# One-hot products of a block moved behind its second float32 product, and their sums copied in runs of four words

**Profile.** The page is one execution under the profiler, slowest core; times in us unless marked ns, Lnnn a source line. Parts: engine busy times, 40 slices in busy tenths (PEclk is TensorE's granted clock), DMA queues, the critical chain, the costliest instruction groups (busy, mean ns, idle before and its releaser), DMA issues. The chain is left out here.

```text
span 3259.0 us, 50760 instructions
## 1 busy us (share of the span) xinstructions
PE 3114.5 (96%) x17340; PEld 2833.0 (87%) x17340; DVE 2664.6 (82%) x4848; ACT 1094.7 (34%) x1462; POOL 1076.0 (33%) x840
## 2 busy tenths in 40 slices
PE   7999998996989999999999999799999999999998
PEld 7999977996989999999999999688888888888877
DVE  5444543898989999999999986699999999999954
ACT  5545532111322222355555522222222222222242
POOL 1111110110255445444444463333343343333300
PEclk9999998998999999999999999899999999999999
DMA  3211141111699999999999998899999999999911
GB/s 119 62 56 49 47 145 39 44 37 39 221 319 287 286 288 289 295 320 328 328 323 321 328 351 304 330 370 344 362 347 361 345 357 351 357 351 359 336 47 59
DMA packets 405709, 806.62 MB, mean 248 GB/s; under 512 B 36192, under 2 KB 260080, under 8 KB 398192
## 3 DMA queue, kind: packets, MB, share of 16 engines
q0 software_dynamic: 110592, 402.70, 36.2%
q1 hardware_dynamic: 273136, 302.08, 28.2%
q10 hardware_dynamic: 21888, 100.67, 7.8%
HBM read 690.84 MB, written 114.50 MB: 247 GB/s over the span
## 5 line engine op out<-in xcount | busy, mean ns | idle before, releaser
L1501 POOL DMA_INDIRECT h<-in_peer_u,ga_rows x384 | 557.1, 1451 | 642.5 <-DVE ea_acc L1957 467.9
L157 PE MATMUL ea_pa<-x_rest_hi,ea_uhi 128*128 128x384 f32 x2048 | 698.4, 341 | 55.2 <-DVE ea_ulo L1822 53.0
L159 PE MATMUL ea_pa<-x_rest_hi,ea_ulo 128*128 128x384 f32 x2048 | 687.8, 336 | 0.0
L158 PE MATMUL ea_pa<-x_rest_lo,ea_uhi 128*128 128x384 f32 x2048 | 687.0, 335 | 0.0
L1501 POOL DMA_INDIRECT eo_ring<-in_peer_v,ga_rows x384 | 406.4, 1058 | 683.2 <-DVE h L2267 626.1
L2267 DVE SCALAR_TENSOR_TENSOR h<-eo_ring,eo_share,h 128x1024 f32<-128x1024 f32 x384 | 490.1, 1277 | 0.0
L1957 DVE CUSTOM_DVE_ANT_0 h<-h,x_plain 128x1024 f32<-128x1024 f32 x384 | 454.2, 1216 | 31.4 <-DMA h<-in_peer_u,ga_rows 31.3
L157 PEld LDWEIGHTS ea_pa<-x_rest_hi,ea_uhi 128*128 128x128 f32 x2048 | 386.7, 189 | 63.0 <-DVE ea_ulo L1822 29.0
L158 PEld LDWEIGHTS ea_pa<-x_rest_lo,ea_uhi 128*128 128x128 f32 x2048 | 387.1, 189 | 0.0
L159 PEld LDWEIGHTS ea_pa<-x_rest_hi,ea_ulo 128*128 128x128 f32 x2048 | 386.3, 189 | 0.0
L2192 ACT ACTIVATE eo_phi<-eo_prod 128x512 fp32r<-128x512 f32 x192 | 121.7, 634 | 787.4 <-DVE eo_prod L2241 722.6
(11 more groups left out here) (361 smaller groups left out, 5780.7 us busy)
## 6 DMA issues: line engine op xcount, KB each, us to landing
ea_raw<-in_peer_u SPq DMA_DIRECT2D x512, 128.0 KB, 6.4
x_region<-in_peer_v SPq DMA_DIRECT2D x128, 512.0 KB, 10.5
act_scratch<-ea_stage ACTq DMA_DIRECT2D x128, 384.0 KB, 5.9
w_scratch<-x_region ACTq DMA_DIRECT2D x24, 2048.0 KB, 9.6
x_region<-w_scratch SPq DMA_DIRECT2D x16, 1536.0 KB, 11.4
x_region<-act_scratch SPq DMA_DIRECT2D x16, 1536.0 KB, 16.0
eo_wt<-w_scratch SPq DMA_DIRECT2D x16, 1536.0 KB, 10.6
eo_at<-act_scratch SPq DMA_DIRECT2D x16, 1536.0 KB, 14.7
```

What stands on the lines that cost most here:

```text
L157: nc.tensor.matmul(out, w[0], x[0], start=first, stop=False)
L158: nc.tensor.matmul(out, w[0], x[1], start=False, stop=False)
L159: return nc.tensor.matmul(out, w[1], x[0], start=False, stop=last)
L1501: nc.gpsimd.indirect_dma_start(out=dst, out_offset=None, in_=table, in_offset=bass.IndirectOffsetOnAxis(ap=self.rows[:, m % GT, m // GT:m ...
```

**Timings so far.**

- Time, median of 3: 3260.48 us (3259.72 to 3262.16)
- The profiled execution's own time: 3260.75 us
- Its span in the trace: 3259.0 us
- TensorE busy in the span: 96%
- VectorE busy: 82%
- ScalarE busy: 34%
- First to last start of a one-hot product: 1361.0 to 1877.3 us

**Task.**

```python
def peer(x, w_q, keys, U, V):
    ...
        s = jnp.einsum('thpc,hpnc->thpn', q, keys32)
        sv, si = lax.top_k(s, PEER_TOPK)
        ...
        cs, ci = lax.top_k(cand, PEER_TOPK)
        eidx = jnp.take_along_axis(cidx, ci, axis=-1)
        g = jax.nn.softmax(cs, axis=-1)
        u = U[eidx]
        act = jax.nn.gelu(jnp.einsum('thkd,td->thk', u, xb).astype(jnp.float32))
        wgt = (g * act).astype(xb.dtype)
        return jnp.einsum('thk,thkd->td', wgt, V[eidx])
```

**Change tried.** TensorE does both halves of a block's product first and the one-hot products of 16 tokens behind them. ScalarE does both gelus and the block's store first, then copies the four quads. The copy of a quad now walks the 128 rows j outside and the quad's 4 tokens t inside: it writes 4 neighbouring words of SBUF at a time and reads PSUM in steps of 128 words. Before, it read PSUM in order and wrote single words 32 words apart. Semaphores, their counts, the number of buffers and the other engines' code stay.

```diff
@@ -1750,8 +1750,9 @@
 
                     e.wait_ge(w_out[v], (i + 1) * 16)
                     e.wait_ge(w_summed, (i * 2 + v) * (2 * NB) + q + 1 + 4)
-                    dst = wt[:, v, :, q * QUAD:(q + 1) * QUAD].rearrange("p j t -> p t j")
-                    nc.scalar.activation(dst, pw[:, q % 2], ACT.Copy, scale=1.0 / G_SCALE).then_inc(w_ready, 1)
+                    nc.scalar.activation(wt[:, v, :, q * QUAD:(q + 1) * QUAD],
+                                         pw[:, q % 2].rearrange("p t j -> p j t"), ACT.Copy,
+                                         scale=1.0 / G_SCALE).then_inc(w_ready, 1)
 
                 def quad(q, after_hi=lambda r: None):
                     for r in range(4):
@@ -1786,10 +1787,9 @@
                         hi(*at_block(i + W0, r + 2))
                         for n in range(ND_N):
                             gelu(*at_block(i + W0, r + 1), n)
-                            if n == ND_N - 1:
-                                store(*at_block(i + W0, r + 1))
-                            for q in range(2):
-                                weights(i, r // 2, ((r % 2) * ND_N + n) * 2 + q)
+                        store(*at_block(i + W0, r + 1))
+                        for q in range(2 * ND_N):
+                            weights(i, r // 2, (r % 2) * ND_N * 2 + q)
                         if r % 2 == 1:
                             store_weights(i * 2 + r // 2, r // 2)
                 for q in range(W0 + Q_W, TAIL):
@@ -2099,6 +2099,7 @@
                     for r in range(4):
                         for n in range(ND_N):
                             product(*at_block(i + W0, r + 1), n)
+                        for n in range(ND_N):
                             weights(i * 2 + r // 2, (r % 2) * ND_N + n)
                 with e.Fori(W0 + Q_W, TAIL) as i:
                     quad(i)
```

**Predicted.** VectorE was taken to set the pace in the one-hot stretch; 1.1 us of bank wait, less 0.2 saved and 0.39 idle, gave about 0.5 us a block, 24 us, less overlap 20 us: 3280 us, between 3261 and 3325.

**Outcome.** New time over old: 1.0065, so slower.

The changed kernel takes 3281.98 us (3279.43 to 3283.01), the kernel before, beside it, 3260.1 us: a ratio of 1.0065, with a 95% interval of 1.0052 to 1.0077. It is slower by 21.9 us, clear of the noise, inside the range and 2 us from the forecast of 3280 us. The profiled execution took 3279.43 us, with a span of 3277.7 us.

What follows compares the result with a forecast made beforehand.

Steps and rivals of the forecast that it cites:

- VectorE sets the pace before: One-hot stretch: VectorE is the pacing engine, its largest wait 2.9 us, so a gain on other engines alone buys nothing.
- The wait for the banks: Each block needs four banks and has two; the fourth quad ends near 2.85 us against 1.74, 1.1 us more.
- The late first copy: ScalarE reaches a block's first copy behind the gelu and the store's issue, 1.15 us after the one-hot products began.
- The price of the copy: ScalarE's copy in runs of four words takes about 0.6 us, judged by a contiguous 128x512 PSUM pass of 0.598 us.
- The saved change between kinds of product: TensorE saves one of two changes between float32 and one-hot products, estimated at 0.2 us a block.
- TensorE's idle time before: One-hot stretch: TensorE waits 0.39 us a block for VectorE, so its own work is about 10.55 us a block.
- The sum: Net of 0.2 saved and 0.39 waited, about 0.5 us a block is lost, 24 us in 48 blocks, finally 20 us.
- some overlap: Unspecified overlap in the one-hot stretch lowers the expected loss from 24 us to 20 us.
- The price for a copy that stays slow: If the strided PSUM read keeps the copy at 1.07 us, the fourth quad ends 0.9 us later, time near 3325 us.

**Why the prediction was right, but for two terms: four quads in a row, two banks and a late first copy.**

**The main cause.** The change runs a block's four quads of one-hot products one after the other (a quad is four tokens, whose eight matmuls fill one PSUM bank), with two banks for their sums. TensorE then waits for ScalarE to empty the first bank, 0.89 us in each block by the trace, and the stretch of 48 such blocks takes 548.9 us in place of 523.2, 0.54 us more a block. The changed kernel with four banks instead of two took 3259.07 us, like the kernel before (3259.14 us beside it): the whole loss of 22 us hangs on the wait for a bank.

**VectorE sets the pace before: right.** The prediction said that a gain on other engines buys nothing. The faster copy put alone into the kernel before took it from 1.17 to 0.60 us, and the time stayed at 3258.91 us. Before the change VectorE waited for no other engine with its one-hot matrices, and TensorE waited 16.4 us for them in 460 us.

**The wait for the banks: right.** It put the end of the fourth quad at 2.85 us, as 1.15 us to the first copy, two copies of 0.6 us and a quad. The trace has 2.88 us to the next float32 product, against 1.82 us for four quads that wait for nothing (the first blocks with four banks): 1.06 us more, where 1.1 was forecast. The path is a little different from the forecast's. The first copy started 1.30 us after the products (1612.76 to 1614.06), 0.15 us later than forecast, and the idle time stands ahead of the third quad alone: it starts when the first copy has ended, and while it runs, the second copy ends, 0.05 us before the fourth quad starts. With the old, slower copy in the new order the fourth quad did wait for the second copy, 0.26 to 0.29 us a block.

**The late first copy: right.** It was charged to the gelu and to the store's issue, which stand ahead of it on ScalarE. With the store issued behind the copies the first copy started 0.48 us after the gelu's start instead of 1.11, the wait fell from 0.89 to 0.14 us a block and the time to 3259.71 us. So more banks or an earlier first copy mend it, each by itself.

**The price of the copy: right.** The estimate of 0.6 us, from a contiguous pass over as many elements, was measured as 0.596 us. The Trainium skill, "SBUF — State Buffer", section "Door 1: The DMA port swizzle", on SBUF "cachelines", says that consecutive accesses within 16 bytes of SBUF run at full bandwidth and that each one that crosses to a new line pays. The trace agrees for this copy, with 1.166 us for single words 128 bytes apart and 0.596 us for runs of four words. With the old copy in the new order the kernel took 3336.21 us, so the faster copy saved 54 us of what the new order alone would have cost.

**The saved change between kinds of product: too large.** It is the change from float32 to one-hot products and back that each block makes once instead of twice. The estimate was 0.2 us a block, with no row behind it. Entering the one-hot products costs nothing to be seen: the last float32 matmul started at 1612.58 and the first one-hot at 1612.76, 0.18 us, against the usual 0.17. Leaving them costs 0.26 us to the second float32 matmul instead of 0.17. A block in which TensorE waited for nothing took 10.32 us in the kernel before and 10.24 us with the new order and four banks: 0.08 us saved.

**TensorE's idle time before: too small.** The forecast set the new wait against 0.39 us a block, read from the idle column, and so took TensorE's own work as 10.55 us. The blocks that waited for nothing took 10.32 us, so of the 10.9 us a block at VectorE's pace (523.2 us for 48) nearly 0.6 us were free. The idle column counts only from the end of the last matmul's overlapping duration: where it says 0.47 us before a one-hot product at 1429.20, that product starts 0.81 us behind the last float32 matmul instead of 0.18.

**The sum.** Half a microsecond a block, 24 us in 48 blocks, and 20 us in all were forecast; the stretch took 25.7 us longer, 0.54 us a block. By the measured terms a block takes 10.24 + 1.06 = 11.30 us; the shortest ones do, and others take up to 11.54 us, with 0.95 to 1.00 us of idle time ahead of the third quad in some of them. The two terms that were off, 0.12 us too much saved and 0.23 us too much own work, pull opposite ways, so part of the agreement is luck. So is the deduction of 4 us for some overlap, which had no reason behind it: the stretch shows none. In the profiled executions the stretch began 2.9 us earlier and the stages behind it took 4.1 us less. The start alone lies between 1350.7 and 1354.6 us in the six profiled executions; where the 4.1 us came from no run shows.

**The price for a copy that stays slow.** The 3325 us named for it came out 11 us too low in the run with the old copy (3336.21 us). Its 0.9 us a block held: blocks took 12.2 to 12.4 us there against 11.3 to 11.5 with the new copy. It left out that TensorE's clock would fall in that kernel, eight times in the stretch at some 1.6 us each.

**VectorE's new waits** (14.8 us for TensorE) look like a second cause, and were none: with four banks, and the products in the same order as in the changed kernel, they were gone.

**What to carry to other kernels.**

Products that are put together need their sums' banks together: count the banks that one run of products fills, and ask when the engine that empties them can begin, behind all that stands ahead of it in its own order. A stall on an engine that follows another costs only what exceeds its idle time, so compare the two per block before you call it free or costly. Take that idle time from the distance of blocks that wait for nothing (10.32 of 10.9 us here), not from the idle column of pipelined matmuls, which showed 0.39 us of nearly 0.6. A faster copy on an engine that is not the bottleneck buys nothing by itself, but it can be what keeps another change from being worse: here a loss of 22 us instead of 77.

**What the runs showed of the hardware.**

- ScalarE's copy of 128x512 float32 from PSUM took the same time read in steps of 128 words and written in runs of four (0.596 us) as a contiguous pass of that size, a sigmoid, took in the kernel before (0.598 us). Read in order but written in single words 128 bytes apart it took 1.166 us, so the scattered write is what cost time.
- With the old copy in the new order, TensorE waited twice in each block, 1.32 to 1.46 us and 0.26 to 0.29 us, and its granted clock fell to 0.50 behind the waits of nine of the 48 blocks: from 1608 to 1610 us in one of them, with float32 matmuls 0.32 us apart instead of 0.17, and a mean of 0.97 from 1400 to 1860 us. In the other 39 blocks, with the same waits, it stayed at 1.00. It also stayed there with one wait of 0.86 to 1.00 us a block, in the changed kernel, and with single waits of up to 1.37 us, with four banks. What decides between these the runs leave open.
- The first float32 matmul behind one-hot (float16) ones was followed by the next after 0.26 us instead of 0.17; the first one-hot matmul followed the last float32 one after 0.18 us.
